# Chunked attention: values stationary, weights divided by their sums on ScalarE, outputs produced feature-major

**Trace summary.** How to read it: one execution, slowest core, us unless ns; L and a number is a source line. 1 busy time by engine, 2 the same in 40 slices (tenths; PEclk the granted TensorE clock), 3 DMA queues, 4 the chain that set the end, 5 groups by cost and what they waited for, 6 DMA issues and landing times. The chain is left out here.

```text
span 1421.6 us, 15483 instructions
## 1 busy us (share of the span) xinstructions
PE 1225.6 (86%) x6254; PEld 829.3 (58%) x6254; DVE 528.0 (37%) x951; ACT 387.5 (27%) x638; POOL 95.2 (7%) x121
## 2 busy tenths in 40 slices
PE   6999999999999988999998864997877859977782
PEld 5887997897687766888886542333332213333230
DVE  4333444667857387345364534110010001010004
ACT  5222232235433332243253221121111102111112
POOL 1000000000000000000000003111111011111100
PEclk9999999999999999999999986999999988999996
DMA  7322213112123212423322059999999999999994
GB/s 263 116 80 84 75 60 108 71 60 83 45 68 111 88 64 77 165 89 104 118 90 85 5 221 355 335 407 412 410 415 413 418 414 369 406 414 413 411 384 184
DMA packets 50600, 301.66 MB, mean 212 GB/s; under 512 B 8984, under 2 KB 9384, under 8 KB 20450
## 3 DMA queue, kind: packets, MB, share of 16 engines
q1 hardware_dynamic: 41778, 281.06, 51.2%
q0 software_dynamic: 8224, 17.52, 3.8%
q10 hardware_dynamic: 528, 2.10, 0.4%
HBM read 296.77 MB, written 12.93 MB: 218 GB/s over the span
## 5 line engine op out<-in xcount | busy, mean ns | idle before, releaser
L1770 PE MATMUL e_u<-w_raw,xT 128*64 128x512 f32 x1056 | 241.3, 602 | 60.3 <-DMA w_raw<-in_w 56.9
L1770 PEld LDWEIGHTS e_u<-w_raw,xT 128*64 128x64 f32 x1056 | 80.6, 138 | 215.7 <-issue 211.6
L2063 DVE SCALAR_TENSOR_TENSOR tn<-tn,e_u 64x512 f32<-64x512 f32 x32 | 21.7, 679 | 419.4 <-ACT tn L1994 419.4
L286 DVE TENSOR_TENSOR s_lo<-s_raw,s_hi 128x2048 fp32r<-128x2048 f32 (+1 forms) x68 | 138.5, 2037 | 42.7 <-ACT s_hi L281 41.8
L281 ACT CAST s_hi<-s_raw 128x2048 fp32r<-128x2048 f32 (+1 forms) x68 | 115.8, 1703 | 104.5 <-PE pz L529 34.7
L1780 PE MATMUL e_y<-w_raw,hidT 128*64 128x512 f32 x528 | 124.5, 615 | 15.5 <-ACT hidT L1989 15.0
L513 PE MATMUL pz<-hT_hi,s_hi 128*128 128x512 f32 x256 | 103.6, 405 | 11.7 <-DVE s_lo L286 11.7
L1984 ACT COPY xT<-e_x 128x512 f32<-128x512 f32 x32 | 18.8, 586 | 318.4 <-PE e_x L1755 318.4
L497 PE MATMUL pz<-hT_hi,s_hi 128*128 128x512 f32 x256 | 102.8, 402 | 0.0
L513 PE MATMUL pz<-hT_lo,s_hi 128*128 128x512 f32 x256 | 100.9, 394 | 0.0
L513 PE MATMUL pz<-hT_hi,s_lo 128*128 128x512 f32 x256 | 100.9, 394 | 0.0
(11 more groups left out here) (355 smaller groups left out, 1914.7 us busy)
## 6 DMA issues: line engine op xcount, KB each, us to landing
w_raw<-in_w SPq DMA_DIRECT2D x198, 1024.0 KB, 27.1
s_raw<-in_w_mix SPq DMA_DIRECT2D x30, 1024.0 KB
s_raw<-in_w_gb SPq DMA_DIRECT2D x32, 768.0 KB
s_raw<-in_w_out_pieces SPq DMA_DIRECT2D x4, 1024.0 KB
w_raw<-ys_scratch SPq DMA_DIRECT2D x8, 512.0 KB, 7.8
x_sb<-in_x SPq DMA_DIRECT2D x4, 512.0 KB, 4.6
rel_bias<-in_rel_tiles POOLq DMA_DIRECT2D x8, 256.0 KB, 3.0
decay<-in_decay POOLq DMA_DIRECT2D x8, 256.0 KB, 4.6
```

The lines of the kernel that those rows point to most:

```text
L286: nc.vector.tensor_tensor(w_lo[n % 2][:, 0:w], w_raw[n % 2][:, 0:w], w_hi[n % 2][:, 0:w].bitcast(F32), ALU.subtract).then_inc(w_split, 1)
L1770: m = nc.tensor.matmul(ps_u[o][lo:lo + FIRST, :], xT[b][:, k * FIRST:(k + 1) * FIRST], raw[j][:, kk * FF:(kk + 1) * FF], start=k == 0, sto ...
L2063: nc.vector.scalar_tensor_tensor(tn[:], tn[:], 1.0, ps_u[b][0:FIRST, :], ALU.add, ALU.mult).then_inc(s_hm, 1)
```

**Old kernel.**

- median of 3 runs: 1422.15 us (1420.71 to 1425.05)
- the profiled execution: 1423.21 us, span 1421.6 us
- mean granted TensorE clock: 0.963 of full speed
- TensorE busy (PE): 1225.6 us, 86% of the span, 6254 matmul records
- TensorE weight loads (PEld): 829.3 us, 58%
- VectorE busy (DVE): 528.0 us, 37%
- ScalarE busy (ACT): 387.5 us, 27%

**Reference program.**

```python
def reference(x, mem, ...):
    h = _rmsnorm(x, norm_mix[l])
    z = h @ w_in[l]
    (a_x, a_g, b_q, b_k, b_v, c_q, c_k, c_v, c_g, d_q, d_k, d_v, gates) = _split_columns(z)
    y_a = _rg_lru_branch(...)
    y_b = _chunk_attention(b_q, b_k, b_v, ca_rel_bias[l])
    y_c = _retention(...)
    y_d = _diff_attention(...)
    x = x + jnp.sum(sigmoid(gates) * (ys @ w_branch[l]), axis=2) @ w_out[l]
    x = x + _memory_cross_attention(...)
    x = x + _hier_moe(...)

def _chunk_attention(q, k, v, rel_table):
    ...
    s = jnp.einsum("bcqhd,bckhd->bhcqk", q, k_band).astype(jnp.float32) * (CA_HD ** -0.5)
    ...
    s = jnp.where(valid[None, None, :, None, :], s + bias[None, :, None], -jnp.inf)
    p = jax.nn.softmax(s, axis=-1).astype(v.dtype)
    o = jnp.einsum("bhcqk,bckhd->bcqhd", p, v_band)
    return o.reshape(b, n, CA_HEADS * CA_HD)
```

**Modification.** The product with the values changes roles: the values (128 tokens x 64) are stationary and the turned weights (128 x 128) are moved. The two heads of a pair write partitions 0 to 63 and 64 to 127 of one bank, alternating block by block, and the result has the features on partitions, so that the transposes of the outputs and the buffers `o_b` go. The division by the sums can no longer be one VectorE instruction on the outputs: VectorE takes the reciprocals of a step's two sums, and ScalarE multiplies the exponentials with them in place, before they are turned. The output banks are now two (`pa[4]`, `pa[5]`), used in turn, and the split into high and low parts reads them directly.

```diff
--- before.py
+++ after.py
@@ -289,7 +289,6 @@
         with ExitStack() as c:
             p_b = [nc.alloc_sbuf_tensor_at(f"b_p{i}", [P, N], F32, offset=x_at + 2048 * i) for i in range(4)]
             pT_b = [nc.alloc_sbuf_tensor_at(f"b_pT{i}", [P, N], F32, offset=x_at + 2048 * (4 + i)) for i in range(2)]
-            o_b = [nc.alloc_sbuf_tensor_at(f"b_o{i}", [P, T, P], F32, offset=x_at + 2048 * (6 + i)) for i in range(2)]
             pd = [nc.alloc_sbuf_tensor_at(f"c_p{i}", [P, 10 * P], F32, offset=x_at + 5120 * i) for i in range(2)]
             o_c = [nc.alloc_sbuf_tensor_at(f"c_o{i}", [P, T, P], F32, offset=x_at + 2048 * (5 + i)) for i in range(2)]
             sq_c = nc.alloc_sbuf_tensor_at("c_sq", [P, 2 * T, HD], F32, offset=x_at + 2048 * 7)
@@ -335,7 +334,7 @@
             pz = [psum(c, f"pz{j}") for j in range(2)]
             pa = [psum(c, f"pa{j}") for j in range(6)]
             ps_s, ps_c, ps_y = pa[0:2], pa[0:4], pa[5]
-            ps_tb, ps_ob = pa[2:4], pa[4]
+            ps_tb, ps_ob, ps_yb = pa[2:4], pa[4], pa[4:6]
             ps_t, ps_o = pa[2], pa[3:5]
             ps_r, ps_i = pa[0:2], pa[2:4]
             ps_w = [pa[0:4], [pz[0], pz[1], pa[4], pa[5]]]
@@ -344,8 +343,8 @@
             g_gate, g_tanh, g_unit, g_mul, g_sum, g_hi, g_lo, o_mm, o_x, x_back, m_in = (
                 sem("g_" + n) for n in ("gate", "tanh", "unit", "mul", "sum", "mhi", "mlo", "omm", "ox", "x", "mem"))
             b_in = [sem(f"b_in{i}") for i in range(4)]
-            b_mask, b_s, b_min, b_exp, b_t, b_pT, b_pv, b_o, b_tp, b_hi, b_lo = (
-                sem("b_" + n) for n in ("mask", "s", "min", "exp", "t", "pT", "pv", "o", "tp", "yhi", "ylo"))
+            b_mask, b_s, b_min, b_exp, b_rec, b_nrm, b_t, b_pT, b_pv, b_hi, b_lo = (
+                sem("b_" + n) for n in ("mask", "s", "min", "exp", "rec", "nrm", "t", "pT", "pv", "yhi", "ylo"))
             c_in = [sem(f"c_in{i}") for i in range(4)]
             c_s, c_p, c_pv, c_o, c_v, c_sq, c_th, c_y, c_tp, c_hi, c_lo = (
                 sem("c_" + n) for n in ("s", "p", "pv", "o", "var", "sqrt", "tanh", "y", "tp", "yhi", "ylo"))
@@ -553,27 +552,23 @@
                     if 0 <= s - 1 < U_B // 2:
                         u = s - 1
                         for e in range(2):
-                            pe.wait_ge(b_exp, 2 * u + e + 1)
+                            pe.wait_ge(b_nrm, 2 * u + e + 1)
                             wait_over(pe, b_pT, 2 * (u - 1) + e + 1)
                             p_turn(ps_tb[e], p_b[2 * (u % 2) + e], u % T + 1).then_inc(b_t, 1)
                     if 0 <= s - 2 < U_B // 2:
                         u = s - 2
                         k, t = divmod(u, T)
                         if t == 0:
-                            wait_over(pe, b_o, k)
-                        for e in range(2):
-                            pe.wait_ge(b_pT, 2 * u + e + 1)
-                            o = (e * T + t) * HD
-                            for b in range(t + 1):
-                                last = nc.tensor.matmul(ps_ob[:, o:o + HD], pT_b[e][:, b * P:(b + 1) * P],
+                            wait_over(pe, b_lo, k - 1)
+                        for b in range(t + 1):
+                            for e in range(2):
+                                if b == 0:
+                                    pe.wait_ge(b_pT, 2 * u + e + 1)
+                                last = nc.tensor.matmul(ps_yb[k % 2][e * HD:(e + 1) * HD, t * P:(t + 1) * P],
                                                         vtok[:, BV, b, (2 * k + e) * HD:(2 * k + e + 1) * HD],
-                                                        start=(b == 0), stop=(b == t))
-                            last.then_inc(b_pv, 1)
-                    k, r = divmod(s - 6, T)
-                    if r == 0 and 0 <= k < KB:
-                        pe.wait_ge(b_o, k + 1)
-                        wait_over(pe, b_lo, k)
-                        y_turn(o_b, k).then_inc(b_tp, 1)
+                                                        pT_b[e][:, b * P:(b + 1) * P], start=(b == 0), stop=(b == t))
+                                if b == t:
+                                    last.then_inc(b_pv, 1)
 
                 def step_c(s):
                     k, r = divmod(s - 4, 2)
@@ -601,7 +596,7 @@
                         if k:
                             pe.wait_ge(c_o, k)
                         else:
-                            pe.wait_ge(b_o, KB)
+                            pe.wait_ge(b_lo, KB - 1)
                         for e in range(2):
                             for i in range(T):
                                 o = (e * T + i) * HD
@@ -839,7 +834,15 @@
                                                  accum_out=rsum_b[:, at:at + 1]).then_inc(b_exp, 1)
                     k, r = divmod(s - 6, T)
                     if r == 0 and 0 <= k < KB:
-                        y_hi(b_tp, b_hi, BQ0, k)
+                        act.wait_ge(b_pv, 2 * T * (k + 1))
+                        nc.scalar.copy(zR[:, BQ0 + k, :], ps_yb[k % 2][:]).then_inc(b_hi, 1)
+                    if s < U_B // 2:
+                        k, t = divmod(s, T)
+                        w = (t + 1) * P
+                        act.wait_ge(b_rec, s + 1)
+                        for e in range(2):
+                            p, at = p_b[2 * (s % 2) + e][:, 0:w], (2 * k + e) * T + t
+                            nc.scalar.activation(p, p, ACT.Copy, scale=rsum_b[:, at:at + 1]).then_inc(b_nrm, 1)
 
                 def step_c(s):
                     k, r = divmod(s, 2)
@@ -1079,18 +1082,16 @@
                             dve.wait_ge(b_t, 2 * u + e + 1)
                             wait_over(dve, b_pv, 2 * (u - 1) + e + 1)
                             nc.vector.tensor_copy(pT_b[e][:, 0:w], ps_tb[e][:, 0:w]).then_inc(b_pT, 1)
-                    k, r = divmod(s - 5, T)
-                    if r == 0 and 0 <= k < KB:
-                        rs = rsum_b[:, 2 * T * k:2 * T * (k + 1)]
-                        dve.wait_ge(b_pv, 2 * T * (k + 1))
-                        do.after(nc.vector.reciprocal(rs, rs))
-                        wait_over(dve, b_tp, k - 1)
-                        nc.vector.tensor_tensor(o_b[k % 2][:].rearrange("p t (e d) -> p t e d", e=2), by_head(ps_ob[:]),
-                                                rs.rearrange("p (e t) -> p t e", e=2).unsqueeze(3).to_broadcast(
-                                                    [P, T, 2, HD]), ALU.mult).then_inc(b_o, 1)
+                    if s < U_B // 2:
+                        k, t = divmod(s, T)
+                        rs = rsum_b[:, 2 * k * T + t:(2 * k + 1) * T + t + 1:T]
+                        dve.wait_ge(b_exp, 2 * s + 2)
+                        nc.vector.reciprocal(rs, rs).then_inc(b_rec, 1)
                     k, r = divmod(s - 7, T)
                     if r == 0 and 0 <= k < KB:
-                        y_lo(b_hi, b_lo, BQ0, k)
+                        dve.wait_ge(b_hi, k + 1)
+                        nc.vector.tensor_tensor(zR[:, BK0 + k, :], ps_yb[k % 2][:], zR[:, BQ0 + k, :].bitcast(F32),
+                                                ALU.subtract).then_inc(b_lo, 1)
 
                 def centre(k):
                     o = o_c[k % 2][:].rearrange("p t (e d) -> p (t e) d", e=2)
```

**Effect.** Run time stayed within half a per cent, down by 0.33%.

The changed kernel takes 1416.96 us (median of 13 runs, 1415.54 to 1418.46) against 1422.33 us (13 runs, 1418.33 to 1425.05): ratio 0.9967, 95% interval 0.9958 to 0.9975. That is 5.4 us less, about half of what was forecast.

A forecast was written before the change was run, and what follows sets the result against it. TensorE's issue was taken to bound the interleaved attention; 8 us from the values and about 2 us from the output turns gave 1422.15 - 10 = 1412.2 us, range 1406 to 1419.

The forecast's parts named there:

- What bounds the stretch: Attention interleaved with projections, about 105 to 228 us: TensorE's issue sets the pace, and its savings shift all that follows.
- The output turns: TensorE in the attention: the 16 output transposes, 2.4 us, go; counted as about 2 us since they partly overlap.
- The overlap of halves: Value matmuls: records holding half the array overlap, 0.06 us each instead of 0.11, so 160 records save 8 us.
- The step that failed: Value matmuls: 0.06 us a record, from score groups' (0.50 - 0.32)/3, applied to all 160 records, with no border cost.
- The division: 32 ScalarE divisions, about 0.4 to 0.7 us each, between exponential and turn; some 3 us of slack stay.
- The feared waits: Steps where a cast stands before the exponentials: slack used up, 16 waits of about 1 us.
- The far side: Slack used up, 16 waits, no overlap of value matmuls: 1422.15 - 2 + 16 = 1436 us; slower given 0.05.

**Why the prediction was wrong in size and right in kind.**

It said 1412.2 us, 10 us faster. Measured were 1416.96 us against 1422.33, ratio 0.9967 (0.9958 to 0.9975), 5.4 us faster.

**The main cause.** The change saves TensorE time in a stretch where TensorE's issue sets the pace, and gives half of it back at the borders between the full array and column halves. A column half is what a stationary operand of 64 columns takes of the array; a group is the run of value records in one attention step; the stretch goes from the VectorE copy that ends piece 6 of the projection to the one that ends piece 15, and holds all products with the values. It took 144.56 us before and 139.25 us after the change, 5.31 us less. Leaving out the 16 output turns gave 1.63 us of this (the kernel with the roles swapped but stationary values of the full 128 columns took 142.93 us). The halves gave 3.68 us more, in two opposite parts. Against 0.112 us in that full-width kernel a record costs 0.055 us, so 160 records save 160 x 0.057 = 9.1 us; and the 16 groups cost (9.1 - 3.68)/16 = 0.34 us each, 5.4 us together. The second part was measured by itself: with the values of two steps in one group, 8 groups instead of 16 and every record the same, the stretch fell from 139.25 to 136.60 us, 0.33 us for each group saved.

**What bounds the stretch: right.** TensorE was busy for the whole of it before and after at a granted clock of 1.00, and the saved time went through all later stages up to the experts: in the profiled execution the changed kernel was 6.4 us ahead at the end of the memory attention, 1.15 us of it from an earlier start, 5.7 us at the experts' first matmul with their weights and 4.8 us at its end.

**The output turns: nearly right.** Put at about 2 us, measured 1.63.

**The overlap of halves: right in kind, its size in part by luck.** The saving was put at 8 us, 0.06 us a record instead of 0.11; measured were 0.055 us and 9.1 us. Two rows carried this, and both were read too simply. The 0.06 came from four score records busy for 0.50 us, less a mean duration of 0.32. But the last of them lasts 0.27 us, so that sum gives 0.08; and the trace has two pairs of records 0.21 us apart, which is 0.10 us a record. The other row set 0.23 us a record in the experts' halves against 0.57 at full width, a factor of 2.5. But of the 16 full-width records four start 0.85 us behind the one before them, at half the clock, as these two stretches of them show (granted clock 1.00, then 0.51; third number from the end):

```profile
796.30:800.30 4.00, 3.86 (x12) 1.55 (x10) 2.22 (x5) 2.33 (x3) 0.00 (x0) 1.00 0.00 0
803.30:806.60 3.30, 3.30 (x5) 1.33 (x4) 0.00 (x0) 0.49 (x1) 0.00 (x0) 0.51 0.02 5
```

At full clock both kinds start every 0.43 us, one record at full width and a pair in halves:

```profile
796.34 1.88 PE L728 MATMUL pz<-m_pT,m_v 128*128 128x512 f32 x4
888.81 4.89 PE L1770 MATMUL e_u<-w_raw,xT 128*64 128x512 f32 x22
```

That is a factor of 2, and half of 0.11 us is the 0.055 that was measured.

**The step that failed: nothing was charged for changing the array's shape.** The sum took the cost of a record inside a group of halves, (0.50 - 0.32)/3, from a group's own start to its end, and used it for whole groups. What lies around such a group was left out, and the profile of before showed it. In nearly every step of the attention, turns of full width came behind scores on 64 rows, and weight loads of a step with 256-column scores have an idle time there:

```profile
194.45 0.20 PEld L540 LDWEIGHTS pa<-ident,b_p 128*128 128x128 f32 x2 [0.33 <-issue]
194.63 1.86 PEld L568 LDWEIGHTS pa<-vtok,b_pT 128*128 128x128 f32 x16
196.41 0.19 PEld L490 LDWEIGHTS pz<-s_hi,hT_hi 128*128 128x128 f32 x1
```

The first row comes behind half-array scores and has 0.33 us of idle time on "issue" (0.12 us where the scores have 128 columns); the other two borders, full width on both sides, have none. The first scores, too, started 0.21 us behind the last projection record, where the projection's own follow each other at 0.12. The change put groups of halves at just these two borders, and both then showed 0.17 us of idle. A step of 8 value records, which needed 2.99 us, needs 2.89: of the 8 x 0.057 = 0.46 us that its records save, 0.34 are given back. The first step with 4 value records, which has no output turn to lose, even took 2.46 us instead of 2.34. The Trainium skill, "TensorEngine Tiling (Array Packing)", section "Tiling Modes", says "Mode switching requires drain", and that changing to another tile of the same mode does not. The traces agree: switching costs 0.33 to 0.34 us in and out together, records of the two halves start 6 ns apart inside a group, and with stationary values of the full width the gap isn't there. That it is a drain which takes the time is the page's account; the traces show the weight load held back.

**The division: right.** It was forecast to lie in slack: some 3 us were to be left between the divided weights and their turn, and in the changed kernel 2.9 us lay between the end of a division and its turn (210.53 to 213.47 us). With the divisions and reciprocals left out the stretch took the same 139.25 us. The feared waits did not occur; time was lost at every step, but not to them.

**The far side** that was named, 1436 us by 16 new waits and no overlap of the value records, did not come about in either part. Halves with the two heads one after the other, the poorest overlap that was measured, still gave 142.30 us in the stretch.

**Open:** whether fewer groups also lower the end time. With two steps in a group it was 1416.68 us, ratio to the kernel before 0.9959 (0.9944 to 0.9975), which cannot be told from the change itself.

**What to carry to other kernels.**

Column halves doubled the rate of small float32 matmuls, but each visit to them between full-width work cost a third of a microsecond here, as much as six value records save at 0.057 us each; so count the groups as well as the records, and gather the work of one shape. A rate read inside a group is not the price of the group: read from the last record before it to the second record behind it, and look for idle weight loads at the borders. Where data decide how much later work there is, judge an altered kernel by the stretch and not by its end.

**What the runs showed of the hardware that was not expected.**

- Two halves overlap even when they are not alternated in the stream, as long as few records of one come first (the other half's first record started when three were still to start): groups of 4 and 8 records took 0.44 and 0.66 us in either order, and only at 12 and 16 did the order cost 0.27 and 0.49 us. Which record belongs to which half is inferred.
- The border costs on both sides: the first record in halves starts 0.20 us behind the last full-width turn instead of 0.11, and the first full-width projection record 0.20 us behind the last record in halves, where it came at 0.08 us before the change and at 0.03 with full-width values. The next projection record follows at 0.20 to 0.22 us in all three.
- A float32 record of the full width costs the same 0.11 us with 64 moved columns and a 128-column weight load (16 in 1.90 us) as with 128 moved columns (16 in 1.95 us).
